# A hybrid attention and pooling block: rebuilt front, moving sums behind the rotated keys, roots as powers on GpSimd, output weight split among the modulation pieces

## The diff under test

The front is reordered: loads of shift and scale weights and of `x` come in another order, the last half chunk of the scale goes through TensorE as a row, the columns are finished in two halves, the first three token tiles are modulated and split in halves, one root per tile is taken instead of one per pair, and ScalarE splits every second tile of `w_in`. The squares of the projected rows are taken after the last tile, from SBUF, and their roots with a power on GpSimd in place of Newton steps on VectorE. Splits of `w_in`'s pooled columns, `w_pool`, `w_uv` and the key latents move from GpSimd to ScalarE, so that the moving sums follow the rotated keys directly. The first four latents are turned between the two halves of the third pooled group. GpSimd splits `w_o` after 16 modulation pieces instead of 24 (`MOD_FIRST` itself, which other engines wait for, stays 24).

```diff
+    HALVED = 3
+    def h_part(t, last):
+        return 2 * t + (2 if last else 1) if t < HALVED else t + HALVED + 1
+    def h_parts(t):
+        return ((0, HK), (HK, KT)) if t < HALVED else ((0, KT),)
...
-    MOD_FIRST = 3 * KT
+    MOD_FIRST, MOD_EARLY = 3 * KT, 2 * KT
...
         load_sh1(0)
         load_ada(0)
-        for src, r, n in ((b_ada, 0, 48), (g_mix, ROW_MIX, 8), (g_ffn, ROW_FFN, 8), (pool_scale, ROW_POOL, 4)):
-            sp.dma_start(ROWS[r:r + n, :], src.rearrange("l (r n) -> (l r) n", n=P)).then_inc(S["rows_in"], 16)
         sp.dma_start(POSI[:], positions.rearrange("b (t p) -> p (b t)", p=P), allow_slow_non_contiguous=True).then_inc(S["pos_in"], 16)
         sp.dma_start(FREQ[:], freqs.partition_broadcast(P)).then_inc(S["freq_in"], 16)
         load_sh1(1)
+        load_sh1(2)
         load_ada(1)
+        for src, r, n in ((b_ada, 0, 48), (g_mix, ROW_MIX, 8), (g_ffn, ROW_FFN, 8), (pool_scale, ROW_POOL, 4)):
+            sp.dma_start(ROWS[r:r + n, :], src.rearrange("l (r n) -> (l r) n", n=P)).then_inc(S["rows_in"], 16)
+        load_sh1(3)
         load_x(0)
+        load_ada(2)
+        load_last_scale(0, sc1_in[3])
+        load_last_scale(2, S["sc1_last"])
         load_x(1)
-        load_sh1(2)
-        load_ada(2)
-        load_sh1(3)
-        load_ada(3)
         for i in range(4):
-            sp.dma_start(WTMraw[:, 2 * i:2 * i + 2, :], win_d[:, 2 * i:2 * i + 2, 0:TM]).then_inc(wtm_in[i], 16)
+            load_wtm(i)
...
+        def load_last_scale(t0, s):
+            sp.dma_start(ADA0[:, 3, t0:t0 + 2], ada_d[:, HK + t0:HK + t0 + 2, 3 * HALF:4 * HALF]).then_inc(s, 16)
...
+        def root1(t):
+            pool.wait_ge(S["ss1"], t + 1)
+            inverse_root(RS[:, t:t + 1], SS[:, t:t + 1], 1, S["rs1"])
+            pool.wait_ge(S["rs1"], t + 1)
...
+        root1(0)
+        h_hi(0, 0, HK)
+        wtm_hi(0)
+        root1(1)
+        wtm_hi(2)
+        h_hi(0, HK, KT)
+        h_hi(1, 0, HK)
+        root1(2)
+        h_hi(1, HK, KT)
+        root1(3)
+        h_hi(2, 0, HK)
+        h_hi(2, HK, KT)
+        for t in range(3, NT):
+            if t + 1 < NT:
+                root1(t + 1)
+            h_hi(t, 0, KT)
...
+        pool.wait_ge(S["tm_sq"], B["tm_sq"] + NT)
+        pool.tensor_scalar(MEAN[:], SS[:, 0:NT], 1.0 / QR, EPS, ALU.mult, ALU.add)
+        then(pool.tensor_scalar(VAR[:, 0:NT], SS[:, NT:2 * NT], 1.0 / LAT, EPS, ALU.mult, ALU.add))
+        pool.tensor_tensor(RS[:, 0:NT], MEAN[:], NHALF[:], ALU.pow).then_inc(S["rs1"], 1)
+        pool.tensor_tensor(RS[:, NT:2 * NT], VAR[:, 0:NT], NHALF[:], ALU.pow).then_inc(S["rs1"], 1)
...
-        wu_hi(2)
-        pool.wait_ge(S["tm_norm"], NT)
-        pool.tensor_scalar(CKV[:, HI], TMO[:, :, QR:QR + LAT], 1.0, 0.0, ALU.mult, ALU.add).then_inc(S["ckv_hi"], 1)
-        pool.wait_ge(S["wp_in"], 16)
-        pool.tensor_scalar(flat(WP[:, HI]), flat(WPraw[:]), 1.0, 0.0, ALU.mult, ALU.add).then_inc(S["wp_hi"], 1)
-        pool.wait_ge(S["wuv_in"], 16)
-        pool.tensor_scalar(flat(WUV[:, HI]), flat(WUVraw[:]), 1.0, 0.0, ALU.mult, ALU.add).then_inc(S["wuv_hi"], 1)
         for i, g in enumerate(GORDER[:-1]):
             pool.wait_ge(S["u_out"], 2 * (i + 1))
             u = U[:, g]
-            src, dst = u, WIN[:, 0]
+            first = WIN_FIRST[i]
+            src, dst = u, WIN[:, first]
             for s in range(g + 1):
+                if i >= 1 and s == 1:
+                    pool.wait_ge(S["pooled"], i)
                 then(pool.tensor_tensor(dst[:, PADW:], src[:, PADW:], src[:, PADW - 2 ** s:PADW + SEQ - 2 ** s], ALU.add))
-                src, dst = dst, WIN[:, (s + 1) % 2]
-                if i == 0 and s == 1:
-                    wu_hi(3)
+                src, dst = dst, WIN[:, (first + s + 1) % 2]
...
-        for q in range(MOD_FIRST):
+        for q in range(MOD_EARLY):
             mod_piece(q)
...
         for j, k in enumerate(WO0_ORDER):
...
-        for q in range(MOD_FIRST, N_MOD):
+        for q in range(MOD_EARLY, N_MOD):
...
+        def tm_squares(t):
             act.wait_ge(S["tm_out"], t + 1)
+            act.activation(JUNK2[:, 0:QR], TMO[:, t, 0:QR], ACT.Square, accum_out=SS[:, t:t + 1])
+            act.activation(JUNK2[:, QR:QR + LAT], TMO[:, t, QR:QR + LAT], ACT.Square,
+                           accum_out=SS[:, 8 + t:9 + t]).then_inc(S["tm_sq"], 1)
+            act.wait_ge(S["tm_sq"], B["tm_sq"] + t + 1)
...
+        def wtm_hi(i):
+            act.wait_ge(wtm_in[i], 16)
+            act.activation(flat(WTM[:, HI, 2 * i:2 * i + 2, :]), flat(WTMraw[:, 2 * i:2 * i + 2, :]),
+                           ACT.Copy).then_inc(S["wtm_hi_act"], 1)
...
+        modulate1(0, 0, HK)
+        act.wait_ge(S["sc1_row"], B["sc1_row"] + 1)
+        act.activation(SCROW[0:1], PS[0:1, 3, :], ACT.Copy).then_inc(S["sc1_out"], 1)
         squares1(1)
-        act.wait_ge(S["sh1_rows"], 1)
-        act.activation(SHROW[0:1], PS[0:1, 4:6, :], ACT.Copy).then_inc(S["sh1_out"], 1)
+        wtm_hi(1)
+        modulate1(0, HK, KT)
+        wtm_hi(3)
+        modulate1(1, 0, HK)
+        squares1(2)
+        modulate1(1, HK, KT)
+        squares1(3)
+        modulate1(2, 0, HK)
+        modulate1(2, HK, KT)
+        tm_out(0)
+        squares1(4)
+        for t in range(3, NT):
+            modulate1(t)
+            tm_out(t - 2)
+            if t + 2 < NT:
+                squares1(t + 2)
+        tm_out(NT - 2)
+        tm_out(NT - 1)
         for t in range(NT):
-            modulate1(t)
-            if t == 0:
-                squares1(2)
-                squares1(3)
-            elif t == 1:
-                squares1(4)
-                tm_out(0)
-                squares1(5)
-            elif t < 4:
-                squares1(t + 4)
-            else:
-                tm_out(t - 3)
-        for t in range(NT - 3, NT):
-            tm_out(t)
-        def u_out(i):
+            tm_squares(t)
...
         u_out(0)
+        act.wait_ge(S["wp_in"], 16)
+        act.activation(flat(WP[:, HI]), flat(WPraw[:]), ACT.Copy).then_inc(S["wp_hi"], 1)
+        act.wait_ge(S["wuv_in"], 16)
+        act.activation(flat(WUV[:, HI]), flat(WUVraw[:]), ACT.Copy).then_inc(S["wuv_hi"], 1)
+        act.wait_ge(S["wu_ready"], 2)
+        wu_hi(2)
         u_out(1)
+        act.wait_ge(S["tm_norm"], NT)
+        act.activation(CKV[:, HI], TMO[:, :, QR:QR + LAT], ACT.Copy).then_inc(S["ckv_hi"], 1)
+        wu_hi(3)
+        act.wait_ge(S["acc_done"], 7)
+        u_out(2, (0,))
         for t in range(4):
             lt_hi(t)
-        act.wait_ge(S["acc_done"], 7)
-        u_out(2)
+        u_out(2, (1,))
...
+        def wtm_lo(i):
+            if i % 2:
+                dve.wait_ge(S["wtm_hi_act"], B["wtm_hi_act"] + i // 2 + 1)
+            else:
+                dve.wait_ge(S["wtm_hi"], i // 2 + 1)
+            lo(flat(WTM[:, LO, 2 * i:2 * i + 2, :]), flat(WTMraw[:, 2 * i:2 * i + 2, :]),
+               flat(WTM[:, HI, 2 * i:2 * i + 2, :]), S["wtm_ready"])
...
+        scaled(0)
+        accumulate(2, 0, 2)
+        dve.wait_ge(S["colsum"], 1)
+        dve.wait_ge(S["sh1_sum"], 1)
+        then(dve.tensor_tensor(MOD[:, 0:12], PS[:, 7, 0:12], COLS[:, 0:12], ALU.add))
+        dve.scalar_tensor_tensor(G1[:, 0:4], MOD[:, 8:12], 1.0, COLS[:, ROW_MIX:ROW_MIX + 4], ALU.add, ALU.mult).then_inc(S["mod_half"], 1)
+        accumulate(2, 2, 4)
+        accumulate(3, 0, 2)
+        h_lo(0, 0, HK)
+        wtm_lo(0)
         dve.wait_ge(S["colsum"], 2)
-        dve.wait_ge(S["sh1_sum"], 1)
-        then(dve.tensor_tensor(MOD[:, 0:16], PS[:, 7, 0:16], COLS[:, 0:16], ALU.add))
-        dve.scalar_tensor_tensor(G1[:], MOD[:, 8:16], 1.0, COLS[:, ROW_MIX:ROW_MIX + 8], ALU.add, ALU.mult).then_inc(S["modcols"], 1)
-        for i in range(4):
-            if i == 2:
-                h_lo(0, 0, 4)
-            if i == 3:
-                h_lo(0, 4, KT)
-            dve.wait_ge(S["wtm_hi"], i + 1)
-            lo(flat(WTM[:, LO, 2 * i:2 * i + 2, :]), flat(WTMraw[:, 2 * i:2 * i + 2, :]),
-               flat(WTM[:, HI, 2 * i:2 * i + 2, :]), S["wtm_ready"])
-        roots1(2)
-        for t in range(1, NT):
+        then(dve.tensor_tensor(MOD[:, 12:16], PS[:, 7, 12:16], COLS[:, 12:16], ALU.add))
+        then(dve.tensor_tensor(MOD[:, 12:16], MOD[:, 12:16], PS[:, 7, 16:20], ALU.add))
+        dve.scalar_tensor_tensor(G1[:, 4:8], MOD[:, 12:16], 1.0, COLS[:, ROW_MIX + 4:ROW_MIX + 8], ALU.add, ALU.mult).then_inc(S["modcols"], 1)
+        scaled(1)
+        wtm_lo(1)
+        wtm_lo(2)
+        h_lo(0, HK, KT)
+        wtm_lo(3)
+        h_lo(1, 0, HK)
+        scaled(2)
+        h_lo(1, HK, KT)
+        scaled(3)
+        h_lo(2, 0, HK)
+        h_lo(2, HK, KT)
+        for t in range(3, NT):
+            if t + 1 < NT:
...
-        dve.wait_ge(S["tm_out"], NT)
-        inverse_root(SS[:, 0:8], 8, QR, S["rs1"])
-        dve.wait_ge(S["rs1"], 5)
...
+        pooled(0)
         wu_lo(3)
+        for t in range(4):
+            lt_lo(t)
+        pooled(1)
```

(164 more changed lines are left out.)

132 lines of the change are left out of this document (56 added, 76 removed).

## The computation

```python
mod = (silu(c) @ w_ada + b_ada)                     # 6 x 1024 columns
sh1, sc1, gt1, sh2, sc2, gt2 = split(mod, 6)
h = rmsnorm(x, g_mix) * (1.0 + sc1) + sh1           # x: 1024 tokens x 1024
proj = h @ w_in                                     # 448 latent columns + 512 pooled
c_q, c_kv = rmsnorm(proj[..., :256], g_q), rmsnorm(proj[..., 256:384], g_kv)
k_rope = apply_rope(proj[..., 384:448], cos, sin)   # 4 heads, chunk-causal MLA
y_mla = softmax(mask((q_lat @ c_kv.T + q_rope @ k_rope.T) * SM_SCALE)) @ c_kv @ w_uv
y_pool = ((trailing means over 2, 4, 8, 16 tokens of u) - u) @ w_pool * pool_scale
x = x + gt1 * (concat([y_mla, y_pool]) @ w_o)
h = rmsnorm(x, g_ffn) * (1.0 + sc2) + sh2
x = x + gt2 * ((silu(h @ w_gate) * (h @ w_up)) @ w_down)
out = rmsnorm(x, g_final)
```

## The kernel as it stood

| | before |
|---|---|
| median of 3 runs | 1009.78 us (1009.44 to 1011.52) |
| profiled execution | 1010.19 us, span 1008.4 us |
| TensorE (PE) busy | 976.7 us, 97% |
| VectorE (DVE) / ScalarE (ACT) / GpSimd (POOL) busy | 647.6 / 447.0 / 428.4 us |
| chain that ended last, by engine | PE 86%, POOL 5%, DMA 2%, DVE 2%, ACT 2% |

### Profiler output for the unedited kernel

One profiled execution on the slowest core, in us unless ns is written; L12 is line 12 of the kernel. 1 busy time (PEld: TensorE's weight loads), 2 busy tenths in 40 slices (PEclk: granted clock), 3 DMA queues, 4 the chain that ended last, 5 costly groups with the idle time before them and its releaser, 6 DMA issues.

```text
span 1008.4 us, 12428 instructions
## 1 busy us (share of the span) xinstructions
PE 976.7 (97%) x4557; PEld 801.8 (80%) x4557; DVE 647.6 (64%) x770; ACT 447.0 (44%) x749; POOL 428.4 (42%) x343
## 2 busy tenths in 40 slices
PE   4999999998999999999999999999999999999997
PEld 0688877797888887888888888888888888888885
DVE  5638977685634469984663764764766764747853
ACT  1582256885622675534243243243244442634442
POOL 1333785699512240164454455455452200037503
PEclk9899999999999999999999999999999999999999
DMA  8903200641225253645635635635547998665632
GB/s 316 378 24 100 80 1 1 199 132 46 85 84 167 84 167 82 187 148 159 199 122 157 194 130 157 186 138 156 180 144 284 319 358 330 241 202 171 213 126 104
DMA packets 119960, 165.19 MB, mean 164 GB/s; under 512 B 8726, under 2 KB 61786, under 8 KB 119900
## 3 DMA queue, kind: packets, MB, share of 16 engines
q1 hardware_dynamic: 119900, 164.40, 48.7%
HBM read 124.26 MB, written 40.11 MB: 163 GB/s over the span
## 4 chain that ended last, share of the span: by engine, by line
PE 86%; POOL 5%; DMA 2%; DVE 2%; ACT 2%; SPq 1%; issue 1%; POOLq 0%; DVEq 0%; ACTq 0%
PE PS L2354 41%; PE PS L2388 21%; PE PS L2272 9%; PE PS L2003 8%; PE PS L2066 3%; POOL MODACC L853 3%; DMA ADAS<-in_w_ada 2%; POOL MODRING L852 1%; PE PS L2192 1%; ACT HTf L1002 1%; DMA MODRING<-in_w_ada 1%; PE PS L2206 1%; PE PS L2302 1%; SPq L474 0%; PE PS L2039 0%
## 5 line engine op out<-in xcount | busy, mean ns | idle before, releaser
L2388 PE MATMUL PS<-RE 128*128 128x512 f32 x924 | 210.2, 389 | 0.0
L2388 PEld LDWEIGHTS PS<-RE 128*128 128x128 f32 x924 | 173.5, 188 | 36.4 <-issue 0.5
L1452 DVE TENSOR_TENSOR RE<-REraw,RE 128x1024 fp32r<-128x1024 f32 x77 | 108.2, 1442 | 71.5 <-ACT RE L1291 70.8
L1291 ACT ACTIVATE RE<-REraw 128x1024 fp32r<-128x1024 f32 x77 | 81.4, 1061 | 100.7 <-DMA REraw<-t_scratch 66.4
L2354 PE MATMUL PS<-HT,WS 128*128 128x512 f32 x528 | 123.3, 389 | 0.1
L2354 PE MATMUL PS<-HB,WS 128*128 128x512 f32 x528 | 123.2, 389 | 0.0
L2354 PEld LDWEIGHTS PS<-HT,WS 128*128 128x128 f32 x528 | 99.0, 188 | 21.0 <-issue 0.5
L2354 PEld LDWEIGHTS PS<-HB,WS 128*128 128x128 f32 x528 | 99.1, 188 | 20.6
L2354 PE MATMUL PS<-HT,W 128*128 128x512 f32 x480 | 110.8, 389 | 0.0
L2354 PEld LDWEIGHTS PS<-HT,W 128*128 128x128 f32 x480 | 89.9, 188 | 18.6
L1853 DVE TENSOR_TENSOR SG<-PS,PV 128x512 f32<-128x512 f32 x22 | 15.1, 685 | 95.8 <-PE PS L2354 95.6
(11 more groups left out here) (274 smaller groups left out, 1836.8 us busy)
## 6 DMA issues: line engine op xcount, KB each, us to landing
REraw<-h_scratch SPq DMA_DIRECT2D x77, 256.0 KB, 4.9
h_scratch<-SG SPq DMA_DIRECT2D x55, 256.0 KB, 2.4
TW<-in_w_down SPq DMA_DIRECT2D x22, 512.0 KB, 4.6
t_scratch<-TW SPq DMA_DIRECT2D x44, 256.0 KB, 5.0
REraw<-t_scratch SPq DMA_DIRECT2D x44, 256.0 KB, 4.9
ADA<-in_w_ada SPq DMA_DIRECT2D x10, 1024.0 KB, 9.3
REraw<-in_w_down SPq DMA_DIRECT2D x33, 256.0 KB, 6.2
X<-in_x SPq DMA_DIRECT2D x16, 512.0 KB, 8.9
```

Source lines behind the costliest of these rows:

```text
L1291: act.activation(RE[e][:, HI], REraw[e][:, LO], ACT.Copy).then_inc(S["d_hi"], 1)
L1452: dve.tensor_tensor(out_, full, hi.bitcast(F32), ALU.subtract).then_inc(ready, 1)
L2388: ins = pe.matmul(PS[:, D_BASE[p] + j, :], RE[e][:, a, 0, tok(j)], RE[e][:, b, 1, :], start=p in (1, 2, 7) and i == 0 and x_ == 0, stop=i ...
```

## Timing with the edit

The kernel now needs 0.87% more time.

The changed kernel took 1020.05 us in the median (1017.97 to 1021.05), the kernel before 1010.65 us on the same chip. The ratio is 1.0087, with a 95% interval from 1.0070 to 1.0103: slower, by about 9 us. (A ratio here is the time over that of the kernel before, measured on the same chip.) With one of the change's moves held back and another spread out, and the rest of it kept, the kernel took 1000.4 us (ratio 0.9913, 0.9897 to 0.9930).

What follows compares the result with a forecast made beforehand. The prediction took TensorE to bound the kernel, with time to be won only where it starts late or waits. Front 6, middle 2 and weight split 0 summed to 8 us won, giving 1001.5 us, range 996.5 to 1006.

Steps and rivals of the forecast that it cites:

- Middle: TensorE's 1.7 us wait for the evacuation of the raw rotary queries should mostly clear, winning 1.5 to 2 us.
- Weight split: At the output weight: the 3.0 us wait goes, but the late 24th piece loses about 3 us at TensorE; net nothing.
- Front: Projection's start and tiles: first products near 35 us, first tile's end near 41.5 us, not 46.4; 6 us won.
- The forecast's own way to the other side: Late 24th piece starves softmax for 7 us, weight tiles hold the front's gain to 4 us; then about 1013 us.

## Afterwards

### Why the prediction was wrong

1001.5 us was forecast (996.5 to 1006, faster with a chance of 0.90); 1020.05 us was measured, 0.87% slower than before.

The main cause: the moving sums on GpSimd, set right behind the rotated keys, ran beside VectorE's scaling of the projected rows. Eight scalings took 12.3 us instead of 3.3 us, the third pooled weight's low half behind them was late, and TensorE stood still for 7.8 us and then ran at a lower granted clock (0.83 from 100 to 120 us), which cost another 1.8 us. With the sums held until the rows were scaled, and nothing else changed, the pooled stage fell from 57.4 to 49.9 us and the kernel took 1009.2 us (ratio 0.9997).

- Middle, forecast 1.5 to 2 us won by "moving sums right behind the keys, and no root iterations on VectorE". This step failed. The part it looked at came true: TensorE's wait for the raw rotary queries fell from 1.7 to 0.7 us, and the stage from the first query product to the first product with attention probabilities became 1.3 us shorter. But the forecast put nothing down for what the sums do to VectorE's work beside them, and the pooled stage lost 9.5 us. The other half of the step, no root iterations on VectorE, did not pay in that stage either: with the sums held it was still 2.0 us longer than before, and the scaling began 12.5 us after the first pooled product, against 9.4 us before, since it now waited for GpSimd's roots. In 1.6 of the 2.0 us TensorE waited for the key latents' low halves, which stand in VectorE's queue behind four gate multiply-adds that the held sums now stretched (9.8 us instead of 3.1 us). The profile before showed the sign: VectorE's root steps, 0.17 us each when alone, took 1.15 and 1.22 us while GpSimd did the two 1.30 us adds of the key rotation, and the eight scalings, with GpSimd idle beside them, took 3.26 us:

```profile
94.18 0.17 DVE L1413 TENSOR_TENSOR RT<-RS 128x8 f32<-128x8 f32 x1
94.20 1.30 POOL L793 TENSOR_TENSOR TMO<-ropeK 128x512 f32<-128x512 f32 x1
94.38 1.15 DVE L1414 SCALAR_TENSOR_TENSOR RT<-RT,VAR 128x8 f32<-128x8 f32 x1
95.47 1.30 POOL L794 TENSOR_TENSOR TMO<-ropeK 128x512 f32<-128x512 f32 x1
95.56 1.22 DVE L1415 SCALAR_TENSOR_TENSOR RS<-RT,RS 128x8 f32<-128x8 f32 x1
...
97.42 3.26 DVE L1535 SCALAR_TENSOR_TENSOR TMO<-TMO,RS,GQ 128x256 f32<-128x256 f32 x8
```

- Weight split (GpSimd splits `w_o` after 16 modulation pieces instead of 24), forecast "3 us won and about 3 us lost again". The mechanism was right, the loss at TensorE too small. The 3.0 us wait went. The 24th piece ended 56.1 us after the first product with probabilities, and 55.8 us was forecast (252 after 196.2 us); ScalarE stood still for it for 8.4 us, near the 7 us that the forecast's figures give. But TensorE then waited 5.9 us, and with the lower clock behind that wait (0.86 from 260 to 280 us) the attention stage was 3.5 us longer, so about 6.5 us were lost. With the split put back alone that stage was 3.0 us shorter than in the changed kernel, and the whole took 1014.7 us. That both needs could be met was not seen: with 20 pieces, four splits, four pieces and four splits the stage took 117.7 us, 4.5 us less than before.
- Front, forecast 6 us. In the changed kernel's profile it was 2.9 us: the first products came at 37.3 us and the first tile ended at 44.8 us, where 35 and 41.5 us were forecast. Over twelve profiles with this front (two of them slightly edited) it was 2.1 to 7.0 us, measured against 87.2 and 88.0 us before, and 4.3 to 5.1 us in the median (82.9 us). The size was right to within 2 us in the median, though the forecast saw no spread. Nor does the whole of it stay: with the front alone changed, 3.2 us came back as a longer pooled stage, and the kernel took 1008.6 us (ratio 0.9992, interval with 1 in it).
- What the forecast took for limits of the front did not all hold. It saw VectorE's queue between the weight tiles and the first products; leaving out 3.5 us of VectorE's sums did not start these products sooner (35.19 us against 35.20 us), and TensorE had small products to do without a gap until then. Taking eight dummy turns out of TensorE's queue won nothing either (ratio 0.9920 against 0.9913); there a weight tile's low half ended a wait of 0.8 us.

Put together: 2.9 us and 1.3 us won, 9.5 us and 3.5 us lost, 8.8 us lost in all. The forecast's own way to the other side, ScalarE starved for 7 us and a front worth only 4, came about in this profile (8.4 us, 2.9 us), but these two stages alone come to a loss of 0.6 us; the rest is the pooled stage. With both faults cured and the rest of the change kept, the kernel took 1000.4 us (ratio 0.9913). That this is near the forecast of 1001.5 us is chance: by its stages the front gave 6.8 us, the pooled and query stages together lost 0.6 us where 2 were to be won, and the split gave 4.6 us that the forecast had put at nothing.

### What to carry to other kernels

Before work is moved earlier on GpSimd, look at what VectorE does in that stretch and what stands behind it in VectorE's queue: an instruction that is off the path can stretch one that is on it, as here (12.3 us instead of 3.3 us). When a producer serves two consumers, write down by when each needs its parts; moving one ahead as a block only moves the wait, while setting the parts in the order in which they are needed removed both waits here (0.96% of the time of the kernel before). And a gain at the front is worth only what the next stage can take: of 6.5 us won there with the front alone changed, 3.2 us came back one stage later.

### What the runs showed of the hardware

In the changed kernel the stretching is about one for one: between 97.6 and 109.7 us GpSimd did eight instructions (two of the key rotation, four adds of the sums, two short corrections; a memset besides), and VectorE's eight scalings filled just that time, 12.3 us. The Trainium skill's page "SBUF — State Buffer", section "Who interferes with whom", says that VectorE and GpSimd share a pair of SBUF ports, and that of a VectorE instruction with two SBUF inputs and a GpSimd instruction that reads SBUF the second to issue blocks until the first is done, not merely slows. The trace agrees: 1.6 us in the mean for an instruction of 0.48 us, about one GpSimd instruction each. The page also lets a VectorE operation on one tensor and a scalar take the shared pair; with the gain vectors left out, so that each scaling reads one tensor, eight still took 11.5 us, which agrees with that, though no run shows in which mode it went. VectorE instructions that read one input from PSUM kept their time: with the front alone changed, eight low halves of latents went through at 0.55 and 0.28 us while GpSimd added from 113.0 to 117.8 us, the same as with GpSimd idle (125.1 to 126.5 us in the changed kernel).

The front's time goes with one early wait of TensorE. In the changed kernel's profile TensorE waited 3.9 us for a shift weight, and its next sixteen row products took 9.59 us, with a granted clock of 0.52 from 15 to 20 us, so nearly all of that stretch at the lower of the clock's two levels (1.2 and 2.4 GHz). With the split alone set among the pieces, which leaves the front's code as it is, the wait was 1.3 us, the same products took 7.03 us, and the granted clock was 1.00. The landing 1.6 us later (14.63 against 13.00 us) and the 2.6 us of slower products make up the 4.1 us at the first pooled product (85.1 against 81.0 us). Over the twelve profiles with this front, the pooled groups began at 81.0 to 81.5 us where that wait was 1.3 to 2.0 us, at 82.8 or 82.9 us where it was 2.2 to 2.9 us, and at 84.4 to 85.1 us where it was 3.0 to 3.9 us. Why the weight landed later in some executions is not shown.
